# Gathering expert tokens from fp32r high and low parts instead of native fp32

**Trace summary.** How to read it: one execution, slowest core, us unless ns; L and a number is a source line. 1 busy time by engine, 2 the same in 40 slices (tenths; PEclk the granted TensorE clock), 3 DMA queues, 4 the chain that set the end, 5 groups by cost and what they waited for, 6 DMA issues and landing times.

```text
span 1802.3 us, 22688 instructions
## 1 busy us (share of the span) xinstructions
PE 1646.6 (91%) x8135; PEld 952.7 (53%) x8135; DVE 957.3 (53%) x1298; ACT 507.9 (28%) x862; POOL 85.5 (5%) x127
## 2 busy tenths in 40 slices
PE   2169999999999899889999999999999999999983
PEld 1157878788887677744433444344433444344431
DVE  5977888786666776643344343433344343434327
ACT  2034444453454333322112221122211221122121
POOL 5000000100000100200000000000000000000000
PEclk8569999999999999999999999999999999999996
DMA  9969998996668676787999999999999999999963
GB/s 387 421 233 335 377 342 332 339 363 235 223 226 262 229 259 220 258 335 299 424 427 427 427 427 427 427 427 427 427 427 428 427 427 427 427 427 427 425 266 126
DMA packets 132146, 638.83 MB, mean 354 GB/s; under 512 B 12178, under 2 KB 13650, under 8 KB 68322
## 3 DMA queue, kind: packets, MB, share of 16 engines
q1 hardware_dynamic: 117408, 562.07, 77.2%
q0 software_dynamic: 10736, 72.68, 11.2%
q10 hardware_dynamic: 3954, 3.41, 0.6%
HBM read 635.99 MB, written 2.14 MB: 354 GB/s over the span
## 4 chain that ended last, share of the span: by engine, by line
PE 82%; DMA 8%; DVE 8%; issue 1%; ACT 1%; ACTq 1%; DVEq 0%; SPq 0%
PE bank L1016 23%; PE bank L1063 12%; PE bank L698 10%; PE bank L699 10%; PE bank L700 10%; PE bank L993 7%; DMA late<-in_w_up 5%; PE bank L1050 4%; DMA raw<-in_w_ada 3%; DVE acc L1480 3%; PE bank L655 2%; DVE acc_a L1535 1%; PE bank L1005 1%; DVE raw_lo L1520 0%; ACTq L1148 0%
## 5 line engine op out<-in xcount | busy, mean ns | idle before, releaser
L1922 DVE SCALAR_TENSOR_TENSOR out_acc<-bank,comb,out_acc 128x512 f32<-128x512 f32 x264 | 185.8, 746 | 426.2 <-PE bank L1050 426.2
L699 PE MATMUL bank<-raw_lo,hT_hi 128*128 128x512 f32 x704 | 278.5, 396 | 0.0
L1063 PE MATMUL bank<-late,act 128*64 128x512 f32 x1056 | 251.7, 608 | 2.0 <-DVE act L1940 2.0
L1379 ACT ACTIVATE tok_ab<-bank,shift_col,gain_col 128x128 f32<-128x128 f32 (+1 forms) x288 | 106.8, 452 | 348.7 <-PE bank L993 310.0
L1016 PE MATMUL bank<-raw,tok_b 128*64 128x512 f32 x816 | 186.3, 598 | 0.2
L1139 ACT ACTIVATE w_hi_a<-raw 128x1024 fp32r<-128x1024 f32 x104 | 110.3, 1061 | 242.6 <-PE bank L700 165.0
L1016 PE MATMUL bank<-raw,tok_ab 128*64 128x512 f32 x768 | 173.9, 594 | 0.0
L1520 DVE TENSOR_TENSOR raw_lo<-raw,w_hi_a 128x1024 fp32r<-128x1024 f32 x104 | 126.2, 1224 | 89.3 <-ACT w_hi_a L1139 89.3
L1139 ACT ACTIVATE w_hi_b<-raw 128x1024 fp32r<-128x1024 f32 x104 | 109.9, 1062 | 150.2 <-PE bank L700 141.7
L699 PEld LDWEIGHTS bank<-raw_lo,hT_hi 128*128 128x128 f32 x704 | 133.0, 189 | 30.0
L698 PE MATMUL bank<-w_hi_a,hT_hi 128*128 128x512 f32 x352 | 141.3, 401 | 8.3 <-DVE raw_lo L1520 8.3
(11 more groups left out here) (302 smaller groups left out, 1792.6 us busy)
## 6 DMA issues: line engine op xcount, KB each, us to landing
late<-in_w_down SPq DMA_DIRECT2D x132, 1024.0 KB, 18.9
raw<-in_w_gate SPq DMA_DIRECT2D x99, 1024.0 KB, 17.1
raw<-in_w_up SPq DMA_DIRECT2D x99, 1024.0 KB, 19.1
raw<-in_w_in SPq DMA_DIRECT2D x72, 1024.0 KB, 7.1
raw<-in_w_ada POOLq DMA_DIRECT2D x40, 1024.0 KB, 6.0
late<-in_w_gate SPq DMA_DIRECT2D x33, 1024.0 KB, 16.8
late<-in_w_up SPq DMA_DIRECT2D x33, 1024.0 KB, 18.8
raw<-in_w_ada SPq DMA_DIRECT2D x32, 1024.0 KB, 7.3
```

The costliest lines, as they stand in the source:

```text
L699: pe.matmul(o, a_hi, lo, start=False, stop=False)
L1063: last = pe.matmul(bank[half * SLOTS:(half + 1) * SLOTS, 2 + n // 2, :], act[:, c, :], ring[GU + c][:, n, :], start=(c == 0), stop=(c == F ...
L1379: last = act_.activation(dst(k), src[:, :, c, :], ACT.Identity, scale=gain_col[:, k:k + 1], bias=shift_col[:, k:k + 1])
L1922: dve.scalar_tensor_tensor(out=o, in0=bank[:, banks[half], :], scalar=comb[:, tb, bass.ds(X, 1)], in1=o, op0=ALU.mult, op1=ALU.add).then_i ...
```

**Starting point.**

- Time, median of 3 runs: 1802.98 us (1802.56 to 1805.87)
- Profiled execution: 1804.4 us, span 1802.3 us
- TensorE matmuls busy: 1646.6 us, 91%
- VectorE busy: 957.3 us, 53%
- ScalarE busy: 507.9 us, 28%
- Read from HBM: 635.99 MB, 354 GB/s over the span
- Moved in most slices from 855 us to 1667 us: 427 GB/s, DMA engines 9 tenths busy or more
- TensorE matmuls of the gather, 128 columns (L993): 133.2 us busy, 1024 records of 284 ns

**Task.**

```python
def moe_ffn(h, router_w, router_b, w_gate, b_gate, w_up, b_up, w_down, b_down):
    logits = (h @ router_w + router_b).astype(jnp.float32)
    top_v, top_i = lax.top_k(logits, TOP_K)
    top_w = jax.nn.softmax(top_v, axis=-1)
    combine = jnp.sum(jax.nn.one_hot(top_i, N_EXPERTS, dtype=jnp.float32) * top_w[..., None], axis=-2)
    out = jnp.zeros(h.shape, jnp.float32)
    for e in range(N_EXPERTS):
        g = jnp.minimum(h @ w_gate[e] + b_gate[e], SWIGLU_LIMIT)
        u = jnp.clip(h @ w_up[e] + b_up[e], -SWIGLU_LIMIT, SWIGLU_LIMIT)
        act = g * jax.nn.sigmoid(SWIGLU_ALPHA * g) * (u + 1.0)
        out = out + combine[..., e:e + 1] * (act @ w_down[e] + b_down[e]).astype(jnp.float32)
    return out.astype(h.dtype)
```

**Change tried.**

`h2` is split once into `h2_hi`, its fp32r rounding made by ScalarE, and `h2_lo`, the rest, made by VectorE, in buffers of `x` and of the mixer that are free by then. Both are made after turn 1 in program order; the loop's gathers and the last ones multiply both parts by an fp32r selection matrix and add them up in PSUM. The two gathers ahead of the loop stay native fp32.

```diff
+        sel_r = place("sel_r", [P, TB, P], F32R, at=o_hT + 133 * KB)
+        h2_hi = place("h2_hi", [P, TB, D], F32R, at=RAW_SLOTS * 8 * KB)
+        h2_lo = place("h2_lo", [P, TB, D], F32R, at=o_acc)
...
+            def gather_split(g, pieces):
+
+                for b in pieces:
+                    if b == 0:
+                        pe.wait_ge(sel_ready, g + 1)
+                        pe.wait_ge(h_done, 8)
+                    pe.wait_ge(tok_copied, g * 4 + b)
+                    for c in range(4 * b, 4 * b + 4):
+                        o = bank[:, 7, (c % 4) * P:(c % 4 + 1) * P]
+                        for part in (h2_hi, h2_lo):
+                            for tb in range(TB):
+                                last = pe.matmul(o, part[:, tb, c * P:(c + 1) * P], sel_r[:, tb, :],
+                                                 start=(part is h2_hi and tb == 0), stop=(part is h2_lo and tb == TB - 1))
+                    last.then_inc(gathered, 1)
...
@@ gather_one
-                        for tb in range(TB):
-                            last = pe.matmul(bank[:, 7, (c % 4) * SLOTS:(c % 4 + 1) * SLOTS], h2[:, tb, c * P:(c + 1) * P],
-                                             sel[:, tb, 0:SLOTS], start=(tb == 0), stop=(tb == TB - 1))
+                        o = bank[:, 7, (c % 4) * SLOTS:(c % 4 + 1) * SLOTS]
+                        for part in (h2_hi, h2_lo):
+                            for tb in range(TB):
+                                last = pe.matmul(o, part[:, tb, c * P:(c + 1) * P], sel_r[:, tb, 0:SLOTS],
+                                                 start=(part is h2_hi and tb == 0), stop=(part is h2_lo and tb == TB - 1))
...
             with pe.Fori(0, FULL) as q:
-                turn(q * 2 + 2, 0, True, q + 2)
-                turn(q * 2 + 3, 1, True, q + 2)
+                turn(q * 2 + 2, 0, True, q + 2, gather_split)
+                turn(q * 2 + 3, 1, True, q + 2, gather_split)
...
@@ ScalarE
             turn(1, 1, 1)
+            act_.wait_ge(bias_copied, GU)
+            for i in range(4):
+                cols = slice(i % 2 * 2 * COLS, (i % 2 + 1) * 2 * COLS)
+                copy(h2_hi[:, i // 2, cols], h2[:, i // 2, cols]).then_inc(h_hi_done, 1)
...
@@ VectorE
-            def select(X):
+            def select(X, to=sel_r):
...
             rows_lo(0)
+            dve.wait_ge(gathered, 8)
+            for i in range(4):
+                dve.wait_ge(h_hi_done, 4 + i + 1)
+                cols = slice(i % 2 * 2 * COLS, (i % 2 + 1) * 2 * COLS)
+                dve.tensor_tensor(h2_lo[:, i // 2, cols], h2[:, i // 2, cols], h2_hi[:, i // 2, cols].bitcast(F32), ALU.subtract
+                                  ).then_inc(h_done, 1)
```

More of the change, by code:

```diff
@@ L1854, in _ @@
             pairs_end = E - 2
-            def select(X):
+            def select(X, to=sel_r):
                 for j in range(2):
                     for tb in range(TB):
-                        ins = dve.tensor_scalar(sel[:, tb, j * SLOTS:(j + 1) * SLOTS], slot_id[:, :],
+                        ins = dve.tensor_scalar(to[:, tb, j * SLOTS:(j + 1) * SLOTS], slot_id[:, :],
                                                 pos1[:, tb, bass.ds(X + j, 1)], None, ALU.is_equal)
@@ L1866, in select_one @@
                 for tb in range(TB):
-                    ins = dve.tensor_scalar(sel[:, tb, 0:SLOTS], slot_id[:, :], pos1[:, tb, bass.ds(X, 1)], None, ALU.is_equal)
+                    ins = dve.tensor_scalar(sel_r[:, tb, 0:SLOTS], slot_id[:, :], pos1[:, tb, bass.ds(X, 1)], None, ALU.is_equal)
                 ins.then_inc(sel_ready, 1)
@@ L1873, in _ @@
             dve.wait_ge(consts_made, NCONST)
-            select(0)
+            select(0, sel)
             for tb in range(TB):
@@ L1976, in _ @@
             dve.wait_ge(gathered, 4)
-            select(2)
+            select(2, sel)
             dve.wait_ge(row_in["ln1"], 32)
```

**Estimate beforehand.** TensorE and the weight stream were taken as almost level in the expert loop, weights binding later; 1803 - 5 (waits) + 97 (gathers) + 4 (split) gave about 1897 us. Predicted 1895 us, range 1797 to 1903 us.

**Outcome.** The kernel needs nearly the same time, 0.22% more.

The changed kernel takes 1807.65 us (median of 12 runs, 1804.79 to 1811.58) against 1802.94 us before (12 runs, 1801.67 to 1805.90): 1.0022 times as long, 95% interval 1.0013 to 1.0031. That is 4.7 us more, not 92. Its profiled execution took 1806.19 us, span 1804.3 us.

What follows compares the result with a forecast made beforehand.

Steps and rivals of the forecast that it cites:

- Which limit holds in the loop: Expert loop, later pairs: weights set the pace; saved TensorE time buys nothing, additions beyond 1.2 us a pair are paid.
- The price of a short fp32r matmul: Gathers in the expert loop: matmuls 0.23 us apart, as with 512 columns; 6.9 us more a pair, 97 us in all.
- The other bound of the prediction: Loop gathers: the floor is the weight load, about 125 ns, 64 times; a gather stays at 8.0 us.
- The sum on record: Whole kernel: 1803 - 5 + 97 + 4, given as about 1897 us.
- the waits for weights: Later part of the expert loop: about 5 us of TensorE waits, subtracted from the added gather time.
- The delay of turn 2: Start of turn 2: four ScalarE split copies of about 1.06 us delay the copy TensorE needs, some 4 us once.
- The way to the other side: Expert loop: short fp32r matmuls at weight-load pace, weights absorb 4 us; 1803 us, or about 1797; same 0.30, faster 0.15.
- The tail: Last two gathers, with 64 columns: should stay near 8 us; quicker loads would save a few us.

**Why the prediction was wrong.**

**The main cause of the measured 4.7 us** is the place of the one-time split. ScalarE's four copies (3.88 us) stand ahead of its copy of the gate and up sums at the start of turn 2, the first turn of the expert loop. TensorE waits 2.96 us for that, releases no weight buffer, and with the lower clock that follows (16 matmuls in 4.83 instead of 3.65 us, and 0.4 us on the four matmuls before them) is 4.6 us behind. The weight stream, which at that time has two or three loads of 1 MB in flight (they land 5 to 7 us after their issue), moves 1.90 MB less in 25 us, worth 4.5 us at 427 GB/s. A weight transfer at the end of the loop lands 4.6 us later. The split added alone to the kernel before gave 1807.55 us against 1803.66; the changed kernel with only the split moved into idle time of turn 2 gave 1802.68 us against 1803.43.

**Which limit holds in the loop: right as far as it was tested.** The prediction said that saved TensorE time buys nothing and that more than 1.2 us added to every pair is paid. TensorE needs 57.7 us a pair while it has a lead and the weights need 58.9 us, so saved TensorE time buys nothing; time added to every pair was tried in no run. The new gathers did make a pair 0.16 us shorter (57.54 us), and with the split out of the way the kernel was level with before (interval 0.9979 to 1.0001).

**The price of a short fp32r matmul: the step that failed.** The prediction took the spacing of fp32r matmuls with 512 columns, 0.23 us, for those with 128, and so 6.9 us more a pair and 97 us in all. They start 0.112 us apart, as the native records do (0.111 us), and a piece of sixteen takes 1.94 us against 1.99; instead of 97 us more, TensorE's pairs take 0.16 us less. The 0.23 us was a price of 512 moving columns and not of the format: fp32r matmuls start 0.23 us apart with 512 columns, 0.112 with 128 and again 0.112 with 64. The other bound of the prediction, the pace of the weight loads, was nearly exact: 64 and 128 native columns had cost 2.00 and 2.05 us for sixteen, so the moving side was not the limit. Nor is there a fixed cost of that size for each record, by this line from the timeline of the kernel before, matmuls with one column of weights and 32 moving columns, some 0.03 us apart:

```profile
751.81 1.09 PE L923 MATMUL bank<-rw,shift_col 128*1 128x32 f32 x32
```

That leaves the load of 128 weight columns; no run changed their number alone. The Trainium skill, page "TensorE: Matmul & The Clock Gate", section "LDWEIGHTS (loading the stationary operand)", gives the time of a load in ns as its columns over 1.2, an estimate of 107 ns for 128 columns. The spacing of 112 ns in the trace is near it; the records of the loads themselves last 192 ns and overlap. The sum on record also has a slip: its terms give 1899 us, not 1897, and the waits for weights that it puts at about 5 us are 3.3 us in the trace of the kernel before.

**The delay of turn 2: seen, and its size of 4 us nearly right, in part by luck.** It was taken from the length of the four copies. Of those, TensorE waited for 2.96 us only; the slower clock, which the prediction did not name, brought the loss to 4.6 us.

**The way to the other side: half right.** It said that short fp32r matmuls run at the pace of their weight loads, which fits all that was measured, and that the weight stream absorbs the delay, which does not hold at that place. A busy stream absorbs a wait only out of the loads in flight. The 427 GB/s that the prediction leaned on are reached from about 860 us; between 835 and 840 us the kernel before moved 210 GB/s. The same four copies put in after four pairs of experts, at 1,075 us, where five or six loads were in flight (13 to 15 us from issue to landing), made the same wait of 2.96 us and set TensorE back by 4.7 us, the weights went on at 423 to 428 GB/s, and the kernel took 1803.41 us against 1803.66. Doubled at the early place, the copies made a wait of 6.88 us, and the late transfer landed 7.9 us later.

**The tail: as predicted, close.** A piece of the one-expert gather with 64 columns takes 1.90 us (1697.72 to 1699.62) against 1.93 before.

**What to carry to other kernels.**

A stage limited by its transfers hides a wait of the compute engine only while enough loads are in flight; look at GB/s in windows of a few us, and at the time from issue to landing of a load, around the point where work is added, not at the average of the stage. One-time preparation belongs where its engine waits anyway, behind the operations that the critical engine needs next, even if this takes a turn out of the loop. In this kernel a matmul of few columns with 128 columns of weights costs what fits its weight load, whatever its format, and the check is whether halving the moving columns changed the spacing in the trace.

**What was not expected of the hardware.**

A subtraction pair of VectorE with two SBUF inputs took 5.56 us instead of 1.29 while GpSimd subtracted, and a pair of comparisons 2.57 us instead of 0.48. The Trainium skill, page "GPSIMD Engine Reference", section "Specifications", says that GpSimd shares its SBUF interfaces with VectorE, with contention for VectorE instructions in a 2-port mode or with two SBUF inputs; the subtractions have two and agree. The comparisons have one, and what held them up was not traced. So an idle GpSimd was no free place for the split.

After the 2.96 us wait of TensorE the granted clock was 0.71 of 2.4 GHz in the next 5 us (0.66 in two other runs), a mean between its two levels of 1.2 and 2.4 GHz, which made the price of the wait 4.6 us. And the number format left the pace of the short matmuls alone: 64 fp32r matmuls and the 64 records of 32 native fp32 ones took 7.8 and 8.0 us.
